# A 31-tap depthwise convolution on TensorE: one 128-channel chunk recast as two-tap passes over stacked 64-channel halves

**Trace summary.** The page is one execution under the profiler, slowest core; times in us unless marked ns, Lnnn a source line. Parts: engine busy times, 40 slices in busy tenths (PEclk is TensorE's granted clock), DMA queues, the critical chain, the costliest instruction groups (busy, mean ns, idle before and its releaser), DMA issues.

```text
span 1521.1 us, 18613 instructions
## 1 busy us (share of the span) xinstructions
PE 1470.7 (97%) x7119; PEld 1194.5 (79%) x7119; DVE 710.7 (47%) x1063; ACT 408.3 (27%) x829; POOL 865.7 (57%) x333
## 2 busy tenths in 40 slices
PE   3999999999999999999999999999999999999997
PEld 3788777778888888888898844789689888888886
DVE  6997156553741122112253886441517444454446
ACT  3101133332520111102243376452414111211113
POOL 1857453435755656565568996365154656565651
PEclk9999999999999999999999999999999999999999
DMA  9775222232323232323242300133023232322231
GB/s 344 287 276 193 94 83 70 70 111 83 111 98 110 83 111 83 111 84 111 83 147 92 97 6 1 59 135 112 0 84 106 89 104 90 102 91 101 93 101 66
DMA packets 91912, 162.45 MB, mean 107 GB/s; under 512 B 3469, under 2 KB 44353, under 8 KB 91841
## 3 DMA queue, kind: packets, MB, share of 16 engines
q1 hardware_dynamic: 88720, 155.20, 30.0%
q10 hardware_dynamic: 3121, 6.26, 1.3%
HBM read 159.35 MB, written 2.10 MB: 106 GB/s over the span
## 4 chain that ended last, share of the span: by engine, by line
PE 85%; DVE 8%; ACT 3%; DMA 2%; issue 1%; POOL 0%; DVEq 0%; SPq 0%; ACTq 0%; POOLq 0%
PE bank L708 26%; PE bank L709 26%; PE bank L710 26%; DVE bank L1690 2%; DMA ada_w<-in_w_ada 1%; DVE smx L2056 1%; PE bank L1117 1%; DVE x L1686 1%; DVE bank L1686 1%; PE bank L1187 1%; PE bank L1168 1%; PE bank L961 1%; PE bank L984 1%; ACT junk L1280 1%; PE bank L1144 0%
## 5 line engine op out<-in xcount | busy, mean ns | idle before, releaser
L623 POOL TENSOR_TENSOR w_lo<-w_raw,w_hi 128x2048 fp32r<-128x2048 f32 x119 | 553.9, 4654 | 9.9
L621 POOL TENSOR_SCALAR w_hi<-w_raw 128x2048 fp32r<-128x2048 f32 x119 | 231.6, 1946 | 565.8 <-DMA w_raw<-in_w_in 112.9
L708 PE MATMUL bank<-ht_hi,w_hi 128*128 128x512 f32 (+1 forms) x1200 | 443.2, 369 | 1.0 <-DVE ht_lo L1686 1.0
L709 PE MATMUL bank<-ht_hi,w_lo 128*128 128x512 f32 (+1 forms) x1200 | 440.3, 367 | 0.0
L710 PE MATMUL bank<-ht_lo,w_hi 128*128 128x512 f32 (+1 forms) x1200 | 440.0, 367 | 0.0
L708 PEld LDWEIGHTS bank<-ht_hi,w_hi 128*128 128x128 f32 x1200 | 226.5, 189 | 42.6 <-DVE ht_lo L1686 2.9
L710 PEld LDWEIGHTS bank<-ht_lo,w_hi 128*128 128x128 f32 x1200 | 226.5, 189 | 37.0
L709 PEld LDWEIGHTS bank<-ht_hi,w_lo 128*128 128x128 f32 x1200 | 226.6, 189 | 36.6 <-issue 0.5
L1690 DVE SCALAR_TENSOR_TENSOR uc<-bank,par,uc 128x511 f32<-128x511 f32 x88 | 66.0, 750 | 167.7 <-ACT uc L1656 166.2
L1686 DVE TENSOR_TENSOR facc<-bank,facc 128x512 f32<-128x512 f32 x104 | 72.0, 692 | 118.4 <-PE bank L710 110.5
L1656 ACT ACTIVATE uc<-bank,par 128x512 f32<-128x512 f32 x44 | 34.4, 781 | 257.6 <-PE bank L710 249.8
(11 more groups left out here) (258 smaller groups left out, 2000.4 us busy)
## 6 DMA issues: line engine op xcount, KB each, us to landing
w_raw<-in_w_in SPq DMA_DIRECT2D x27, 1024.0 KB, 5.0
ada_w<-in_w_ada SPq DMA_DIRECT2D x48, 512.0 KB, 7.4
w_raw<-in_w_up SPq DMA_DIRECT2D x22, 1024.0 KB, 4.9
w_raw<-in_w_mlp_in SPq DMA_DIRECT2D x16, 1024.0 KB, 5.2
w_raw<-in_w_mlp_out SPq DMA_DIRECT2D x16, 1024.0 KB, 4.9
w_raw<-in_w_down SPq DMA_DIRECT2D x11, 1024.0 KB, 4.9
w_raw<-in_w_out SPq DMA_DIRECT2D x8, 1024.0 KB, 5.0
w_raw<-in_w_mem_kv SPq DMA_DIRECT2D x8, 1024.0 KB, 5.2
```

The source lines that it names most:

```text
L621: g.tensor_scalar(w_hi[:, r], w_raw[:, r], 1.0, 1.0, ALU.mult, ALU.mult).then_inc(slab_hi, 1)
L623: g.tensor_tensor(w_lo[:, r], w_raw[:, r], w_hi[:, r].bitcast(F32), ALU.subtract).then_inc(slab_split, 1)
L708: inc_free(pe.matmul(o, ah, bh, start=start, stop=False))
L709: pe.matmul(o, al, bh, start=False, stop=False)
```

**Timings so far.**

| | before |
|---|---|
| median of 3 runs | 1524.01 us |
| the runs | 1524.01, 1524.06, 1522.27 us |
| span of the profiled execution | 1521.1 us |
| PE busy over the span | 1470.7 us (97%) |
| DVE busy | 710.7 us (47%) |
| ACT busy | 408.3 us (27%) |
| POOL busy | 865.7 us (57%) |
| chain that ended last, by engine | PE 85%, DVE 8%, ACT 3%, DMA 2% |
| second block's attention with the taps | from about 876 to 965 us |
| busy in 882 to 900 us (18 us) | PE 18.00, DVE 15.29, ACT 13.12, POOL 16.46 |
| busy in 920 to 942 us (22 us) | PE 19.74, DVE 17.31, ACT 13.80, POOL 12.23 |

**Computes.**

```python
a = a_val * jax.nn.sigmoid(a_gate)                 # 512 channels: 4 chunks of 128
a = dwconv_centred(a, conv_dw, conv_dw_b)          # y[t,c] = sum_k w[k,c] * a[t+k-15,c], K = 31
a = layernorm(a, conv_ln_g, conv_ln_b)
a = jax.nn.silu(a)
q = apply_axial_rope(rmsnorm(q, q_norm_g), tabs)   # 8 heads of 64
k = apply_axial_rope(rmsnorm(k, k_norm_g), tabs)   # 2 heads
att = gqa_blocked(q, k, v)                         # softmax(q k / 8) v
mixed = jnp.concatenate([a, att], axis=-1)
return jnp.einsum("bsc,cd->bsd", mixed, w_out)
```

**Modification.** A pass now takes two taps. The upper 64 rows of a new operand `av2[:, g]` hold the 64 channels of half g, the lower 64 rows the same channels one token later; the weight block `tap_m[:, k, g]` is two 64x64 diagonals on top of each other, for taps 2k and 2k+1 (tap 31 is zero). Each of the 16 tap pairs is two matmuls of 128x64 weights, whose outputs go to the two halves of the bank's partitions. The pairs are dealt to 14 steps of the attention in place of 15. ACT issues four DMAs that build `av2`, one more pair of DMAs that turns the halves of the weight columns round (`cdw_x`), and makes 32 blocks of 128x64 in place of 31 diagonals of 128x128, after a few small copies.

```diff
-PE_TAPS = (3, 3, 3, 3, 3, 3, 2, 2, 2, 1, 1, 1, 2, 1, 1)
+TAP_PAIRS = (K2 + 1) // 2
+PE_TAP_PAIRS = (2, 1, 2, 1, 1, 1, 1, 1, 1, 1, 1, 1, 1, 1)
...
-        tap_m = sb("tap_m", [P, K2 - LOW_TAPS - 1, P], where=ph)
+        HC = P // 2
+        tap_m = sb("tap_m", [P, TAP_PAIRS, 2, HC], where=ph)
+        av2 = sb("av2", [P, 2, T + 2 * pad], where=ph)
+        tap_w = sb("tap_w", [P, TAP_PAIRS, 2], where=ph)
+        cdw_x = sb("cdw_x", [P, K2 * CC], where=ph)
+        ident2 = sb("ident2", [P, HC], where=ph)
...
                 if i == 0:
                     t.wait_free(pe)
-                    pe.wait_ge(taps_made, K2)
-                    Tile(T0["w_in2a"] + 4 + DVE_CC).wait_taken(pe)
-                k0 = sum(PE_TAPS[:i])
-                for k in range(k0, k0 + PE_TAPS[i]):
-                    ins = pe.matmul(t.ap[:], tap_of(k), av[:, DVE_CC, k:k + T], start=k == 0, stop=k == K2 - 1)
-                if k == K2 - 1:
+                    pe.wait_ge(taps_made, 2 * TAP_PAIRS)
+                    pe.wait_ge(av2_loaded, 16 * 4)
+                k0 = sum(PE_TAP_PAIRS[:i])
+                for k in range(k0, k0 + PE_TAP_PAIRS[i]):
+                    for g in range(2):
+                        ins = pe.matmul(t.ap[HC * g:HC * g + HC, :], tap_m[:, k, g], av2[:, g, 2 * k:2 * k + T], start=k == 0,
+                                        stop=k == TAP_PAIRS - 1)
+                if k == TAP_PAIRS - 1:
                     ins.then_inc(t.full, 1)
...
+            for g in range(2):
+                act.dma_start(cdw_x[HC * g:HC * g + HC, :],
+                              vec[HC - HC * g:P - HC * g, V_CDW:V_CDW + K2 * CC]).then_inc(tables_loaded, 16)
...
-            act.wait_ge(tables_loaded, 16 * 6)
+            act.wait_ge(tables_loaded, 16 * 8)
...
-            for k in range(K2):
-                w = V_CDW + CC * k + DVE_CC
-                st.done(act.activation(tap_of(k), ident[:], ACT.Copy, scale=vec[:, w:w + 1]), taps_made)
+            Tile(T0["w_in2a"] + 4 + DVE_CC).wait_taken(act)
+            avc = av[:].rearrange("p c t -> p (c t)")
+            for half in range(2):
+                for g in range(2):
+                    at = DVE_CC * (T + 2 * pad) + half
+                    act.dma_start(av2[HC * half:HC * half + HC, g, :],
+                                  avc[HC * g:HC * g + HC, at:at + T + 2 * pad]).then_inc(av2_loaded, 16)
+            own = vec[:, V_CDW:V_CDW + K2 * CC].rearrange("p (k c) -> p k c", c=CC)
+            other = cdw_x[:].rearrange("p (k c) -> p k c", c=CC)
+            st.done(act.activation(tap_w[:, TAP_PAIRS - 1, :], ident[:, 0:2], ACT.Copy, scale=0.0))
+            st.after()
+            for half in range(2):
+                h = slice(HC * half, HC * half + HC)
+                st.done(act.copy(ident2[h, :], ident[h, h]))
+                for g in range(2):
+                    st.done(act.copy(tap_w[h, 0:TAP_PAIRS - half, g], (own if g == half else other)[h, half::2, DVE_CC]))
+            st.after()
+            for k in range(TAP_PAIRS):
+                for g in range(2):
+                    st.done(act.activation(tap_m[:, k, g], ident2[:], ACT.Copy, scale=tap_w[:, k, g:g + 1]), taps_made)
...
-                    if n == len(PE_TAPS) - 1:
+                    if n == len(PE_TAP_PAIRS) - 1:
                         t = Tile(T0["conv31_pe"])
                         t.wait_full(act)
                         st.done(act.activation(ay[:, DVE_CC], t.ap[:], ACT.Identity,
```

More of the change, by code:

```diff
@@ L41 @@
 DVE_CC = CC - POOL_CC - PE_CC
-PE_TAPS = (3, 3, 3, 3, 3, 3, 2, 2, 2, 1, 1, 1, 2, 1, 1)
+TAP_PAIRS = (K2 + 1) // 2
+PE_TAP_PAIRS = (2, 1, 2, 1, 1, 1, 1, 1, 1, 1, 1, 1, 1, 1)
 POOL_PAIRS = 2
-LOW_TAPS = 4
 ADA_BUFS = 7
@@ L226 @@
             ATT2_ORDER += [("zz", NT * (_p + 1) + _m)]
-            ATT2_ORDER += [("conv", NT * (_p + 1) + _m)] * (NT * (_p + 1) + _m < len(PE_TAPS))
+            ATT2_ORDER += [("conv", NT * (_p + 1) + _m)] * (NT * (_p + 1) + _m < len(PE_TAP_PAIRS))
         ATT2_ORDER += [("oo", _p - 1)] * (_m == 0 and _p >= 1)
@@ L310, in build @@
             p1 = sb("p1", [P, T], where=lend)
-        with ExitStack() as lend:
-            tap_low = sb("tap_low", [P, LOW_TAPS, P], where=lend)
         junk = sb("junk", [P, D], mybir.dt.bfloat16)
@@ L424, in build @@
             "gated", "y_gated", "o_hi", "a1_sig", "a1_scanned", "sm_max", "sm_inv", "sm_p"))
-        taps_made = sem("taps_made")
+        taps_made, av2_loaded = sem("taps_made"), sem("av2_loaded")
         tables_made, q_squared, rope_std, ln_std = (sem(n) for n in (
@@ L462, in build @@
         p2 = ((p2c, p2b), (p2a, p2d))
-        def tap_of(k):
-            return tap_low[:, k] if k < LOW_TAPS else not_before[:] if k == LOW_TAPS else tap_m[:, k - LOW_TAPS - 1]
         block = ctx.enter_context(nc.Block())
```

**Effect.** The kernel needs nearly the same time, 0.23% more.

The change made the kernel slightly slower: 1527.33 us median (22 runs, 1522.11 to 1528.65) against 1523.79 us (22 runs, 1517.25 to 1525.34), a ratio of 1.0023 with a 95% interval of 1.0016 to 1.0029. It is small, but clear of the scatter. The profiled execution is one of the quicker ones, 1523.83 us with a span of 1522.1 us, so its trace shows where time may go, not all that the median lost.

The account below looks back on a forecast made before the run. VectorE was taken to bound the attention at 4.20 us a step; TensorE's 14 us saving mostly became idle, 0.5 to 1.5 us was gained at the end, and added preparation lay in slack: 1523.1 us, range 1521.0 to 1525.6 us.

Parts of the forecast that it names:

- No gain from TensorE's saving: Attention steps: VectorE keeps its 4.20 us a step, so nearly all of TensorE's saved 14 us becomes idle time.
- the 14 us saved on TensorE: Convolution taps on TensorE: 31 taps at 0.95 us, 29 us, become 16 pairs at 0.91 us, 15 us.
- The idle time is harmless: Attention steps: of the 14 us saved, nearly all becomes idle TensorE time; no cost was put on it.
- The way to the other side: First attention steps half empty: clock halves, 2.9 us steps become 5.8 us, about 1531 us; slower by over 0.2%: 0.09.
- The preparation lies in slack: ScalarE before the attention: perhaps 1 to 2 us more, within its 4.62 us wait; copies issued some 40 us before use.
- The gain of 0.5 to 1.5 us at the end: Behind VectorE's last tap, with 0.41 us waits for scores: fewer taps and no sum copy in last steps, 0.5 to 1.5 us.

**Why the prediction was wrong.**

**The main cause.** The kernel became slower because TensorE, with some 12 us less work, idles longer in the steps that lead to the products of attention and values; its granted clock falls there from 1.00 to 0.50, and those products lie on the path that sets the end. The chain that ended last, of the kernel before, has them:

```profile
913.06 3.65 PE bank L1117 x16
...
932.30 3.65 PE bank L1117 x16
```

At full clock one set of them takes 3.65 us; where the clock had fallen, 5.00 to 5.35 us. The cut in TensorE's work alone shows it: the kernel before, with 16 of its 31 full-width taps left and nothing added, came to 1525.74 us, a ratio of 1.0016 (1.0003 to 1.0029), and its trace has both sets of products at 5.35 and 5.29 us, 3.3 us too long, in a stretch that is 3.6 us longer. Of the first two sets in each of the eight traces, six of the ten behind waits of 2.02 to 2.67 us ran wholly or in part at the lower clock (in two of these it had fallen before the wait began), and none of the six behind waits of 1.81 us or less. Filling only the steps around these products with repeated passes brought the changed kernel to 1524.16 us (ratio 1.0001); moving three of its own tap pairs into the steps right before them, with no work added, brought 1523.47 us (ratio 1.0002). The change itself stood at 1527.33 us (1.0023).

**No gain from TensorE's saving: right.** The forecast said that VectorE sets the pace of the steps, at 2.10 us a score tile, and that the 14 us saved on TensorE would become idle time. The tile pace is 2.10 us after as well, and the best deal of the pairs comes out level with the kernel before. The 14 us were somewhat too many: a full-width tap takes 0.91 us by the starts of its matmuls, not 0.95, so 31 of them are 28 us, and 16 pairs at 0.93 to 1.01 us are about 16 us. That changes nothing in the outcome.

**The idle time is harmless: wrong, and this is the step that failed.** The sum counted the saved time as worth nothing and costing nothing. It was a cost: the waits before the two sets of products grew from 1.40 and 1.16 us to 2.67 and 2.07 us, and where the clock was down behind such waits a set took 1.35 to 1.70 us longer, up to 3.3 us for the two.

**The way to the other side: right mechanism, wrong place.** As the way to a slower kernel, with a chance of 0.09, the forecast had named a fall of the clock in the first steps, at 1531 us. A fall came there, 0.57 over 892 to 900 us, during 6.95 us of idle time, and it was nearly free: VectorE waited 0.55 us for scores behind it. Filling that gap alone, by issuing the early pairs twice, left the kernel at 1526.20 us. The falls that cost come in the later steps, at the products.

**The preparation lies in slack: right.** The copies and blocks ended some 1.7 us later on ScalarE, which still waited 3.92 us for TensorE. From the first block's attention to the first score matmul of the second it takes 571.6 to 571.8 us in every trace, with the preparation or without; and with all of it in place the kernel can run at 1523.47 us.

**The gain of 0.5 to 1.5 us at the end:** not found. The last score matmuls start 67.2 us after the first ones, against 66.8 us before, and in 876 to 964 us VectorE waits 5.8 us for score tiles both before and after.

**What stays open.** The changed kernel's own trace, of an execution of 1523.83 us, has only the early fall: both sets of products ran in 3.65 us after waits of 2.67 and 2.07 us. That its other executions have the later falls is not shown by a trace of them. It is inferred from the kernels with nearly the same waits, and from the mean granted clock: 0.993 to 0.995 in the four executions of 1522.11 to 1524.14 us, 0.990 to 0.992 in the eighteen of 1525.70 to 1528.65 us. That mean does not say where a fall lies; the traces show falls in the first block as well. What decides in a given execution whether the clock falls was not found.

**What to carry to other kernels.**

Work taken off an engine that looks full but is not the bottleneck cost time here: the engine was TensorE, and the saved time collected into waits ahead of matmuls that are on the path. Before a change that thins out TensorE's work, list where the path goes through it, and read the idle time in front of those places; then try dealing the remaining work so that it lies there; here that took 1523.47 us, against 1527.33 us dealt nearly evenly and 1526.85 us as early as possible. The mean granted clock does not tell the cost: the kernel with the early pairs doubled had a median of 0.995 and took 1526.20 us, the one with the later pairs doubled 0.993 and took 1524.16 us; what counts is what runs while the clock is down.

**What the runs showed of the hardware.**

The granted clock has two levels here, 1.00 and 0.50 of full speed (2.4 and 1.2 GHz). The Trainium skill, "TensorE: Matmul & The Clock Gate", section "Loop structure matters more than you think", says that the loop nest determines whether matmuls stay at the full clock; the trace agrees, since with the same matmuls in another order the products took 3.65 us instead of 5.00 to 5.35 us. What was not expected is that the clock fell at the products behind waits of only 2.02 to 2.62 us, and that it did so only sometimes: after 2.61 us of waiting the first set of products took 3.65 us in one kernel, after 2.62 us it took 5.35 us in another. Where the pairs were dealt as early as possible, the clock was at 0.50 before the waits in front of the products began.

Half-width matmuls, two side by side, cost what the products with the values had suggested: a pair of taps took about 0.93 us where two pairs stood together (878.22 to 880.09 us) and 1.01 us alone (902.85 to 903.86 us), against 0.91 us for a full-width tap with another behind it (two in 905.83 to 907.65 us) and 0.97 us for one alone (937.96 to 938.93 us).
